# Token-row output products of a two-layer decoder step: who casts each weight tile to its high part

## The chip, the cores and the metric

The program runs on one core of one Trainium2 chip. The metric is the device time of one execution in microseconds (us); the median of three runs of the kernel before is 2091.12 us (2087.57 to 2092.41).

## The reference, cut to what matters

```python
# 1024 prompt tokens and 32 sample tokens (1056 rows), D = 1024, float32
for l in range(2):
    h = rmsnorm(x, pre_g[l]) * (1 + scale) + shift
    ...                              # layer 0: pooling mixer, layer 1: forgetting attention
    out = g @ out_w                  # g: (1056, 2048) in layer 0, (1056, 1024) in layer 1
    x = x + gate * rmsnorm(out, post_g[l])
# after layer 0 two normed copies of x are wanted: rmsnorm(x) for the shared K/V,
# and the modulated h of layer 1
```

The part at issue is the last one of each layer: a product with an output weight, then RMSNorm, gate, residual, and in layer 0 the transposed, normed rows for the next stage.

## The kernel before, in words

The program is six stages with a barrier between them: conditioning, pooling, `stage_token_out(0, ...)`, projections, attention, `stage_token_out(1, ...)`. The two calls of `stage_token_out` are what changes; stage A below is the first (`nk` = 16 tiles of depth, names ending in `_t`), stage B the second (`nk` = 8).

Products keep float32 accuracy by splitting each operand in a high part (a cast to fp32r) and a low part (the operand minus its high part), and adding three products: high by high, high by low, low by high.

Token rows are taken in three groups (`TOKEN_GROUPS`): tiles 0 to 2, 3 to 5, and 6 to 8, the last of 32 rows. For each group TensorE (PE) runs over all `nk` weight tiles, so there are `3 nk` jobs: job j = g*nk + k takes weight tile k (128 by 1024) for group g. A job is 18 matmuls at line 947 (3 token tiles, 3 products, 2 halves of 512 columns). Jobs 0 to 47 in stage A, 0 to 23 in stage B.

The weight ring has two raw buffers (`w_raw`), two high (`w_hi`) and two low (`w_lo`). SyncE (SP) issues the load of tile j once `split` says that job j-2's tile has been split (line 79 is the load). For tile 0 ScalarE (ACT) makes the high part (`split_first_high`, L87) and VectorE (DVE) the low part (L93). For every other tile GpSimd (POOL) does both in `split_weights`: it waits until the raw tile has landed and until PE has finished job j-2 (`used`), casts (L108), then subtracts (L110). PE waits for `split` of job j.

In group 0 the other operand is loaded as well: SP loads `mov` tile k (L906), ACT casts it (L973), DVE subtracts (L1018, semaphore `s_low`). The residual rows `x_in` (3 loads, L921) are queued ahead of one weight tile near the end of each group.

After the last job of a group the norm pieces follow, while PE goes on with the next group. ACT copies half of each result (L982), DVE the other half (L1031); ACT squares and sums (L990), takes the square root (L994); DVE scales and gates (L1045) and adds the residual (L1049, semaphore `s_new`); ACT stores the row from its DMA queue (L999 or L1005). In stage A ACT then squares again (L1002) and takes a second root (L1008), and DVE scales the rows into `x_in` (L1054). These rows are transposed by PE (L795), eight slices `k` for each group. The PE code puts slice k of group g-1 right behind job g*nk + 5 + k:

```python
mm.then_inc(w["used"], 1)
if normed and g and 5 <= k < 5 + KD:
    normed.pe(pe, g - 1, k - 5, x_in, s_xn)
```

For each slice DVE writes two scaled copies (L835, L833, semaphore `full`), ACT casts each to its high part (`normed.act`, L810), and DVE subtracts (L815). Every engine runs its own list in the order written; the order on ACT is the one of the code.

Of the kernel before, what the change touches and what calls it, by code (L numbers as in the profile page):

```python
# [18 lines left out]
ALU = mybir.AluOpType  # L19
ACT = mybir.ActivationFunctionType  # L20
AX_X = mybir.AxisListType.X
F32 = mybir.dt.float32
# [5 lines left out]
KD = D // P  # L28
# [28 lines left out]
RAW = 2  # L57
SPL = 2
# [6 lines left out]
def rows_of(i):  # L65

    return P if i < QB else NS
# [15 lines left out]
def split_first_high(act, w, src):  # L83

    kt = src.shape[1]
    act.wait_ge(w["landed"][0], 16)
    act.copy(w["hi"][:, 0, 0:kt, :], w["raw"][:, 0, 0:kt, :]).then_inc(w["hi_ready"], 1)  # L87
# [9 lines left out]
def split_weights(pool, w, jobs):  # L97

    pool.wait_ge(w["split"], 1)
    for j, src in enumerate(jobs):  # L100
        if j == 0:
            continue
        kt = src.shape[1]
        raw, hi, lo = (w[n][:, j % r, 0:kt, :] for n, r in (("raw", RAW), ("hi", SPL), ("lo", SPL)))
        pool.wait_ge(w["landed"][j % RAW], 16 * (j // RAW + 1))
        if j >= SPL:
            pool.wait_ge(w["used"], j - SPL + 1)
        pool.tensor_copy(hi, raw).then_inc(w["hi_ready"], 1)  # L108
        pool.wait_ge(w["hi_ready"], j + 1)
        pool.tensor_tensor(lo, raw, hi.bitcast(F32), ALU.subtract).then_inc(w["split"], 1)  # L110


def product(pe, w, j, kt, acc, act_hi, act_lo, k0, first=True, last=True, moving_ready=None):
# [21 lines left out]
def build(nc, x_prompt, x_sample, state_pool, cache_k, cache_v, cache_logf, page_table, c_prompt,  # L135
# [97 lines left out]
    def weight_ring(tag, arena):  # L233
        return {
            "raw": arena.take(f"w_raw_{tag}", [P, RAW, KD, P]),
            "hi": arena.take(f"w_hi_{tag}", [P, SPL, KD, P], F32R),
            "lo": arena.take(f"w_lo_{tag}", [P, SPL, KD, P], F32R),
            "landed": [sem(f"w_landed_{tag}{i}") for i in range(RAW)],
            "hi_ready": sem(f"w_hi_ready_{tag}"),
            "split": sem(f"w_split_{tag}"),  # L240
            "used": sem(f"w_used_{tag}"),
        }
# [15 lines left out]
    class NormedTranspose:  # L258
# [45 lines left out]
        def act(self, act):  # L304
            for m, k0, A, B, g, k, n in self.parts(0, len(self.rounds)):
                act.wait_ge(self.full, m + 1)
                act.copy(actH[:, k0 + k, g * BANK:(g + 1) * BANK], self.tmp[:, m % self.TMP, :]).then_inc(self.high, 1)
# [226 lines left out]
    def stage_pooling():  # L534
# [40 lines left out]
        with nc.Block() as block:  # L575
# [5 lines left out]
            @block.gpsimd  # L581
            def _(pool):
                for t in range(HIST):
                    pool.memset(inv[:, t:t + 1], 1.0 / (t + 1)).then_inc(s_inv, 1)
                for i in range(2):
                    pool.memset(U[:, i, 0:HIST], 0.0).then_inc(s_pad, 1)
                    pool.memset(win[:, i, :], 0.0).then_inc(s_pad, 1)
                split_weights(pool, w, jobs)
# [173 lines left out]
    class GroupTranspose:  # L762
# [40 lines left out]
                                  x_tok[0:NS, 2, k * P:(k + 1) * P], ident[0:NS, 0:NS])  # L803
            mm.then_inc(self.turned, 1)

        def act(self, act, g):
            n = self.cols(g).stop - self.cols(g).start
            for m, slot, A, B, k in self.parts(g):
                act.wait_ge(self.full, m + 1)
                act.copy(actH[:, slot, self.cols(g)], self.tmp[:, m % 4, 0:n]).then_inc(self.high, 1)  # L810

# [58 lines left out]
    def stage_token_out(layer, mat, nk, load, x_src, targets):  # L870
# [3 lines left out]
        w = weight_ring(tag, a)  # L874
# [10 lines left out]
        jobs = [mat[k * P:(k + 1) * P, :].rearrange("p (a n) -> p a n", a=KD) for g in TOKEN_GROUPS for k in range(nk)]  # L885
# [8 lines left out]
        normed = GroupTranspose(tag, targets, tmp) if targets else None  # L894
        each = 2 if targets else 1

        with nc.Block() as block:  # L897
            @block.sync
            def _(sp):
                for g, tiles in enumerate(TOKEN_GROUPS):  # L900
                    for k in range(nk):
                        stream_weight(sp, w, g * nk + k, jobs[g * nk + k])
                        if g == 0:
                            if k >= 4:
                                sp.wait_ge(s_low, k - 3)
                            sp.dma_start(mov[:, k % 4], load[k]).then_inc(s_in[k % 4], 16)  # L906
                        if g == 0 and k == 4:
                            sp.dma_start(G[:, 0, :], gate_d[layer, 0:1, :].broadcast_to([P, D])).then_inc(s_g, 16)  # L908
                            sp.dma_start(postg[:, :], post_g[layer:layer + 1, :].broadcast_to([P, D])).then_inc(s_g, 16)  # L909
                            for b in range(NB):  # L910
                                sp.dma_start(G[b * NT:(b + 1) * NT, 1, :],  # L911
                                             gate_d[layer, 1 + b:2 + b, :].broadcast_to([NT, D])).then_inc(s_gs, 16)
                        if k == nk - (1 if g == 0 else 2):
                            if g == 0:
                                sp.wait_ge(s_low, nk)
                            elif normed:
                                sp.wait_ge(normed.turned, g * KD)
                            else:
                                sp.wait_ge(s_new, 3 * g)
                            for i, t in enumerate(tiles):  # L920
                                sp.dma_start(x_in[0:rows_of(t), i, :], x_src(t)).then_inc(s_x[i], 16)  # L921

            @block.gpsimd
            def _(pool):
                split_weights(pool, w, jobs)
                if normed:
                    normed.pool(pool, len(TOKEN_GROUPS) - 1)

# [32 lines left out]
            def finished(eng, g, i):  # L961

                if i < 2:
                    eng.wait_ge(s_y, 2 * g + i + 1)
                else:
                    eng.wait_ge(w["used"], nk * (g + 1))

            @block.scalar
            def _(act):
                split_first_high(act, w, jobs[0])  # L970
                for k in range(nk):
                    act.wait_ge(s_in[k % 4], 16 * (k // 4 + 1))
                    act.copy(actH[:, k, :], mov[:, k % 4]).then_inc(s_high, 1)  # L973
                act.wait_ge(s_init, 1)
                act.wait_ge(s_G, 1)
                for g, tiles in enumerate(TOKEN_GROUPS):
                    if g:
                        act.wait_ge(s_out, 48 * g)
                    for i, t in enumerate(tiles):
                        r, n = rows_of(t), 3 * g + i  # L980
                        finished(act, g, i)
                        act.copy(y[0:r, i, 0:BANK], ps[0:r, 2 * (n % 4), :]).then_inc(s_ya, 1)  # L982
                    for i, t in enumerate(tiles):
                        r, n = rows_of(t), 3 * g + i
                        act.wait_ge(s_ya, n + 1)
                        act.wait_ge(s_yd, n + 1)
                        act.wait_ge(s_ss, n)
                        if normed and n:
                            act.wait_ge(s_ss2, 3 * g)
                        act.activation(junk[0:r, :], y[0:r, i, :], ACT.Square,  # L990
                                       accum_out=ss[0:r, 0, t:t + 1]).then_inc(s_ss, 1)
                    act.wait_ge(s_var, each * g + 1)
                    at = slice(tiles[0], tiles[-1] + 1)
                    act.activation(rstd[:, 0, at], rstd[:, 0, at], ACT.Sqrt).then_inc(s_std, 1)  # L994
                    for i, t in enumerate(tiles):
                        r, n = rows_of(t), 3 * g + i
                        act.wait_ge(s_new, n + 1)
                        if normed:
                            act.dma_start(x1_d[t, 0:r], y[0:r, i, :]).then_inc(s_out, 16)  # L999
                            act.wait_ge(s_ss, 3 * g + 3)  # L1000
                            act.wait_ge(s_ss2, n)
                            act.activation(junk[0:r, :], y[0:r, i, :], ACT.Square,  # L1002
                                           accum_out=ss[0:r, 1, t:t + 1]).then_inc(s_ss2, 1)
                        else:
                            act.dma_start(yp[:, t, :] if t < QB else ys, y[0:r, i, :]).then_inc(s_out, 16)  # L1005
                    if normed:
                        act.wait_ge(s_var, 2 * g + 2)
                        act.activation(rstd[:, 1, at], rstd[:, 1, at], ACT.Sqrt).then_inc(s_std, 1)  # L1008
                        normed.act(act, g)
                act.wait_ge(s_out, 16 * TT)  # L1010

            @block.vector
# [50 lines left out]
    def stage_projections():  # L1063
# [44 lines left out]
        with nc.Block() as block:  # L1108
# [16 lines left out]
            @block.gpsimd  # L1125
            def _(pool):
                split_weights(pool, w, jobs)
# [780 lines left out]
```

## Time and profile before

| | us |
|---|---|
| median of three runs | 2091.12 |
| the profiled execution | 2097.22 |
| its span, first to last instruction | 2095.4 |
| stage A, first load to the next barrier | about 628 to 906 |
| stage B | 1950 to 2095 |
| ACT's one table load of a stage, then a root | 1.28, 0.20 |
| DVE's two operations on a row (L1045, L1049), alone | 1.28 + 1.22 |
| the same beside POOL | 1.55 + 3.28 to 3.41 + 1.95 |
| PE busy, whole span | 1873.7 (89%) |
| POOL busy, whole span | 662.0 (32%) |
| ACT busy, whole span | 517.1 (25%) |

Start times in the trace are counted from the start of the span. A row such as "716.94 1.22 PE L947 ... x2 [6.00 <-POOL w_lo_t L110]" says that two matmuls of line 947 began at 716.94 and ended 1.22 us later, and that PE had been idle for 6.00 us, until POOL's subtraction was done. The granted clock of TensorE is 1.00 at 2.4 GHz and 0.50 at 1.2 GHz; a stretch between is a mean over both.

### The profile page before, as it was taken

Reading aid. Unit: us, or ns where it says so; the run is one execution under the profiler, and the core shown is the slowest. Engines: PE = TensorE matmul, PEld = TensorE weight load, DVE = VectorE, ACT = ScalarE, POOL = GpSimd, SP = SyncE. Lnnn points to the kernel's source line nnn. Section 1 sums busy time; section 2 is a strip of 40 time slices with the busy share of each in tenths; the row PEclk is TensorE's granted clock in tenths of the full one; section 3 lists DMA queues with packets and bytes.
Section 4 is the critical chain, followed back from the end, with each engine's and each line's share of the span. In section 5 each row is a group of like instructions: output and inputs, shape, how many; then the busy total and the mean of one; then the engine's idle time right before and its main releaser. Section 6 shows DMA issues by size and latency. Waiting matters only on the chain. (4 is left out here: it accounts for less than half of the span.)

```text
span 2095.4 us, 31659 instructions
## 1 busy us (share of the span) xinstructions
PE 1873.7 (89%) x12427; PEld 1486.4 (71%) x12427; DVE 858.3 (41%) x1232; ACT 517.1 (25%) x991; POOL 662.0 (32%) x546
## 2 busy tenths in 40 slices
PE   6969999999988898669999999599999999998686
PEld 1239999999986686459999999466555655564464
DVE  0425051432614666632111000377666666562344
ACT  2102010111102212211000011145545554453111
POOL 0123332322227778422222223321111111110475
PEclk9989999999999999879999999789999999998799
DMA  8731221212117544223433322557988898877653
GB/s 276 250 103 43 65 69 59 83 45 82 46 63 258 200 147 134 95 55 110 122 84 84 110 91 84 174 182 266 315 279 303 312 322 274 284 262 274 215 194 132
DMA packets 217238, 343.23 MB, mean 164 GB/s; under 512 B 40689, under 2 KB 141666, under 8 KB 216331
## 3 DMA queue, kind: packets, MB, share of 16 engines
q1 hardware_dynamic: 185299, 295.56, 43.0%
q10 hardware_dynamic: 31664, 45.57, 6.2%
q8 instruction: 100, 1.64, 0.3%
q14 instruction: 47, 0.39, 0.1%
q0 software_dynamic: 128, 0.07, 0.0%
HBM read 295.52 MB, written 45.63 MB: 163 GB/s over the span
## 5 line engine op out<-in xcount | busy, mean ns | idle before, releaser
L122 PE MATMUL ps<-actH,w_hi_a 128*128 128x352 f32 x960 | 210.6, 327 | 3.6 <-DVE w_lo_a L93 3.6
L122 PE MATMUL ps<-actH,w_lo_a 128*128 128x352 f32 x960 | 208.1, 324 | 0.0
L122 PE MATMUL ps<-actL,w_hi_a 128*128 128x352 f32 x960 | 207.5, 324 | 0.0
L947 PE MATMUL ps<-w_hi_t,actH 128*128 128x512 f32 (+1 forms) x432 | 144.4, 416 | 61.4 <-DVE actL L1018 31.1
L110 POOL TENSOR_TENSOR w_lo_t<-w_raw_t,w_hi_t 128x1024 fp32r<-128x1024 f32 x70 | 188.5, 2693 | 5.6
L122 PE MATMUL ps<-actH,w_hi_c 128*128 128x352 f32 x792 | 173.2, 327 | 15.5 <-DVE w_lo_c L93 15.5
L122 PE MATMUL ps<-actH,w_lo_c 128*128 128x352 f32 x792 | 171.2, 324 | 0.0
L122 PE MATMUL ps<-actL,w_hi_c 128*128 128x352 f32 x792 | 170.9, 324 | 0.0
L122 PEld LDWEIGHTS ps<-actH,w_hi_a 128*128 128x128 f32 x960 | 163.5, 190 | 4.1 <-DVE w_lo_a L93 3.9
L122 PEld LDWEIGHTS ps<-actH,w_lo_a 128*128 128x128 f32 x960 | 165.7, 189 | 0.0
L1483 POOL TENSOR_SCALAR diag<-ident,rinv 128x128 f32<-128x128 f32 x128 | 75.9, 605 | 282.3 <-DVE rinv L1759 282.1
L122 PEld LDWEIGHTS ps<-actL,w_hi_a 128*128 128x128 f32 x960 | 163.9, 189 | 0.0
L1564 PE MATMUL ps<-ident,K 128*128 128x128 f32 x1024 | 140.6, 281 | 15.9 <-issue 13.8
L108 POOL CAST w_hi_a<-w_raw_a 128x1024 fp32r<-128x1024 f32 (+1 forms) x47 | 42.1, 896 | 333.5 <-PE ps L122 325.0
L122 PEld LDWEIGHTS ps<-actH,w_hi_c 128*128 128x128 f32 x792 | 134.8, 190 | 15.7 <-DVE w_lo_c L93 15.7
L1829 DVE COPY KT<-ps 128x512 f32<-128x512 f32 x128 | 88.4, 691 | 137.9 <-PE ps L1564 137.5
L947 PEld LDWEIGHTS ps<-w_hi_t,actH 128*128 128x128 f32 (+1 forms) x432 | 75.9, 186 | 93.9 <-POOL w_lo_t L110 42.5
L947 PE MATMUL ps<-w_lo_t,actH 128*128 128x512 f32 (+1 forms) x432 | 137.5, 400 | 0.0
L1564 PEld LDWEIGHTS ps<-ident,K 128*128 128x128 f32 x1024 | 112.9, 142 | 34.3 <-issue 30.2
L947 PE MATMUL ps<-w_hi_t,actL 128*128 128x512 f32 (+1 forms) x432 | 137.2, 399 | 0.0
L122 PEld LDWEIGHTS ps<-actH,w_lo_c 128*128 128x128 f32 x792 | 136.4, 188 | 0.0
L122 PEld LDWEIGHTS ps<-actL,w_hi_c 128*128 128x128 f32 x792 | 134.9, 188 | 0.0
(210 smaller groups left out, 2822.5 us busy)
## 6 DMA issues: line engine op xcount, KB each, us to landing
K<-in_cache_k_dram SPq DMA_DIRECT2D x128, 512.0 KB, 5.9
V<-in_cache_v_dram SPq DMA_DIRECT2D x128, 512.0 KB, 5.2
adaw<-in_ada_w_dram SPq DMA_DIRECT2D x12, 2048.0 KB, 8.7
w_raw_t<-in_a_out_w_dram SPq DMA_DIRECT2D x48, 512.0 KB, 3.6
w_raw_a<-in_a_in_w_dram SPq DMA_DIRECT2D x32, 512.0 KB, 4.1
w_raw_t<-in_b_out_w_dram SPq DMA_DIRECT2D x24, 512.0 KB, 3.8
g_d<-g ACTq DMA_DIRECT2D x16, 528.0 KB, 2.7
mov_t<-g_d SPq DMA_DIRECT2D x16, 528.0 KB, 4.5
```

What stands on the lines that cost most here:

```text
L108: pool.tensor_copy(hi, raw).then_inc(w["hi_ready"], 1)
L110: pool.tensor_tensor(lo, raw, hi.bitcast(F32), ALU.subtract).then_inc(w["split"], 1)
L122: mm = pe.matmul(acc[:, c, 0:CH], wt[:, j % SPL, k, :], act[:, k0 + k, c * CH:(c + 1) * CH], start=first and k == 0 and s == 0, stop=last ...
L947: mm = pe.matmul(ps[0:rows_of(t), 2 * (n % 4) + c, :], act[:, k, at], wt[:, c * BANK:(c + 1) * BANK], start=k == 0 and s == 0, stop=k == n ...
L1483: pool.tensor_scalar(diag[:, R % 2, u, h, :], ident[:, :], rinv[:, R % 2, u, h:h + 1], None, ALU.mult).then_inc(s_diag, 1)
L1564: mm = pe.transpose(ps[:, 6 + c // 4, c % 4 * P:(c % 4 + 1) * P], K[:, t % KR, c * P:(c + 1) * P], ident[:, :])
L1829: dve.tensor_copy(KT[:, s // KG % 2, 4:8, s % KG * P:(s % KG + 1) * P], ps[:, 7, :].rearrange("p (c n) -> p c n", c=4)).then_inc(s_Kd, 1)
```

## The change: what it does

In both token-row stages the high part of every weight tile is cast by ACT, in new helper calls `high(j)` put between ACT's other pieces; POOL only subtracts. In group 0 `high(k+1)` follows the cast of `mov` tile k+1. After that, with J = nk*(g+1), the first job of the next group, the order on ACT is: three copies, `high(J+1)`, three squares, `high(J+2)`, the root, then for each of the three rows its store (and second square) and `high(J+3+i)`. In stage A the second root follows, then for each slice k its casts (`normed.act`, now one slice for a call) and `high(J+6+k)`; then the rest up to `high(J+nk)`. The other stages keep `split_weights`.

```diff
+def split_high(act, w, jobs, j):
+    if j >= len(jobs):
+        return
+    kt = jobs[j].shape[1]
+    act.wait_ge(w["landed"][j % RAW], 16 * (j // RAW + 1))
+    if j >= SPL:
+        act.wait_ge(w["used"], j - SPL + 1)
+    act.copy(w["hi"][:, j % SPL, 0:kt, :], w["raw"][:, j % RAW, 0:kt, :]).then_inc(w["hi_ready"], 1)
+
+def split_low(eng, w, jobs, lo, hi):
+    for j in range(lo, hi):
+        kt = jobs[j].shape[1]
+        eng.wait_ge(w["hi_ready"], j + 1)
+        if j >= SPL:
+            eng.wait_ge(w["used"], j - SPL + 1)
+        eng.tensor_tensor(w["lo"][:, j % SPL, 0:kt, :], w["raw"][:, j % RAW, 0:kt, :],
+                          w["hi"][:, j % SPL, 0:kt, :].bitcast(F32), ALU.subtract).then_inc(w["split"], 1)
...
-        def act(self, act, g):
+        def act(self, act, g, only):
             n = self.cols(g).stop - self.cols(g).start
             for m, slot, A, B, k in self.parts(g):
+                if k != only:
+                    continue
...
             def _(pool):
-                split_weights(pool, w, jobs)
+                pool.wait_ge(w["split"], 1)
+                split_low(pool, w, jobs, 1, len(jobs))
...
             def _(act):
-                split_first_high(act, w, jobs[0])
-                for k in range(nk):
+                def high(j):
+                    split_high(act, w, jobs, j)
+
+                def moving_high(k):
                     act.wait_ge(s_in[k % 4], 16 * (k // 4 + 1))
                     act.copy(actH[:, k, :], mov[:, k % 4]).then_inc(s_high, 1)
+
+                high(0)
+                moving_high(0)
+                for k in range(nk):
+                    if k + 1 < nk:
+                        moving_high(k + 1)
+                    high(k + 1)
...
                         act.copy(y[0:r, i, 0:BANK], ps[0:r, 2 * (n % 4), :]).then_inc(s_ya, 1)
+                    J = nk * (g + 1)
+                    high(J + 1)
...                     # the three squares
+                    high(J + 2)
...                     # the root; for each row: wait s_new, store, second square
+                        high(J + 3 + i)
                     if normed:
                         act.wait_ge(s_var, 2 * g + 2)
                         act.activation(rstd[:, 1, at], rstd[:, 1, at], ACT.Sqrt).then_inc(s_std, 1)
-                        normed.act(act, g)
+                        for k in range(KD):
+                            normed.act(act, g, k)
+                            high(J + 6 + k)
+                    for j in range(J + (6 + KD if normed else 6), J + nk + 1):
+                        high(j)
```

## Rows read from the trace of the kernel before

**Rows 1.** Waits, stage A (625 to 880): total us, times, longest.
```profile
PE ps L947 <- POOL w_lo_t L110: 17.6, 11, 6.0
PE ps L947 <- DVE actL L1018: 16.6, 7, 13.0
```

**Rows 2.** Waits, stage B (1948 to 2096): total us, times, longest.
```profile
PE ps L947 <- POOL w_lo_t L110: 12.6, 9, 5.9
```

**Rows 3.** Instructions on the weight tiles: ns minimum, median, maximum.
```profile
L110 POOL TENSOR_TENSOR w_lo_t<-w_raw_t,w_hi_t x70: 2339/2588/3299, 636.3 to 2073.9; 128x1024 fp32r<-128x1024 f32 x70
L108 POOL CAST w_hi_t<-w_raw_t x70: 1027/1041/2073, 634.3 to 2072.7; 128x1024 fp32r<-128x1024 f32 x70
L87 ACT CAST w_hi_t<-w_raw_t x2: 1044/1044/1044, 631.6 to 1955.0; 128x1024 fp32r<-128x1024 f32 x2
```

**Rows 4.** Timeline, one slice of transposes and its pieces, group 1 of stage A.
```profile
759.16 0.49 PE L795 MATMUL ps<-ident,x_in_t 128*128 128x128 f32 x3
759.41 0.71 PE L947 MATMUL ps<-w_hi_t,actH 128*128 128x512 f32 x2
759.69 0.62 DVE L835 TENSOR_SCALAR tmp_t<-ps,kvg 128x384 f32<-128x384 f32 x1 [0.56 <-PE ps L795]
...
760.34 0.52 ACT L810 CAST actH<-tmp_t 128x384 fp32r<-128x384 f32 x1 [2.75 <-DVE tmp_t L835]
...
760.84 0.67 DVE L833 TENSOR_SCALAR tmp_t<-ps,modA,modB 128x384 f32<-128x384 f32 x1
...
761.54 0.51 ACT L810 CAST actH<-tmp_t 128x384 fp32r<-128x384 f32 x1 [0.68 <-DVE tmp_t L833]
...
763.67 0.49 PE L795 MATMUL ps<-ident,x_in_t 128*128 128x128 f32 x3
```

**Rows 5.** Timeline, PE around three gaps of stage A.
```profile
716.94 1.22 PE L947 MATMUL ps<-w_hi_t,actH 128*128 128x512 f32 x2 [6.00 <-POOL w_lo_t L110]
...
722.85 0.64 PE L947 MATMUL ps<-w_hi_t,actH 128*128 128x512 f32 x2
...
789.96 1.22 PE L947 MATMUL ps<-w_hi_t,actH 128*128 128x512 f32 x2 [4.10 <-POOL w_lo_t L110]
790.97 1.05 PE L947 MATMUL ps<-w_lo_t,actH 128*128 128x512 f32 x2
791.83 1.05 PE L947 MATMUL ps<-w_hi_t,actL 128*128 128x512 f32 x2
...
796.81 0.62 PE L947 MATMUL ps<-w_hi_t,actH 128*128 128x512 f32 x2
...
868.38 0.73 PE L947 MATMUL ps<-w_hi_t,actH 128*128 128x512 f32 x2 [2.39 <-POOL w_lo_t L110]
```

**Rows 6.** Busy time in stretches; behind POOL: granted clock, DMA share, GB/s.
```profile
789.90:796.80 6.90, 6.84 (x18) 5.40 (x19) 1.38 (x2) 1.17 (x2) 3.35 (x3) 0.58 0.54 152
```

**Rows 7.** Timeline, DVE and ACT, norm of group 0 and first and last slice.
```profile
717.39 1.55 DVE L1045 SCALAR_TENSOR_TENSOR y_t<-y_t,rstd_t,G_t 128x1024 f32<-128x1024 f32 x1
...
722.72 1.06 ACT L1002 ACTIVATE junk_t<-y_t 128x1024 f32<-128x1024 f32 x1 [5.58 <-DVE y_t L1049]
...
733.50 4.49 DVE L1054 TENSOR_SCALAR x_in_t<-y_t,rstd_t 128x1024 f32<-128x1024 f32 x3
...
746.25 0.62 DVE L835 TENSOR_SCALAR tmp_t<-ps,kvg 128x384 f32<-128x384 f32 x1 [8.25 <-PE ps L795]
...
777.64 0.62 DVE L835 TENSOR_SCALAR tmp_t<-ps,kvg 128x384 f32<-128x384 f32 x1 [0.57 <-PE ps L795]
```

**Rows 8.** Timeline, SP's DMA issues near the end of group 1.
```profile
777.63 1.28 SPq L921 DMA_DIRECT2D x_in_t<-in_x_prompt_dram  x3
778.95 0.43 SPq L79 DMA_DIRECT2D w_raw_t<-in_a_out_w_dram  x1
```

**Rows 9.** Timeline, one moving tile of group 0, from issue to cast.
```profile
691.93 0.43 SPq L906 DMA_DIRECT2D mov_t<-g_d  x1
...
696.68 1.07 ACT L973 CAST actH<-mov_t 128x1056 fp32r<-128x1056 f32 x1 [2.73 <-DMA mov_t<-g_d]
```

## The prediction

> **What bounds the kernel now.** I read the page first (PE busy 89% of the span), then the table of waits over the two token-row stages, then the timeline, engine by engine. Outside them nothing changes, so only these stages count. In stage A PE waited 17.6 us in 11 places for POOL's subtraction and 16.6 us for the moving operand's low part, 13.0 of it at the start [rows 1]; in stage B 12.6 us in 9 places for POOL [rows 2]. All else is PE's own matmuls. Of A's 17.6, three waits (6.00, 4.10, 2.39, rows 5) follow a weight tile that was late because the residual rows were queued ahead of it, as at 777.63 and 778.95 [rows 8]. What POOL's slowness costs by itself is the rest: 5.1 us in A; in B, less the 5.9 at its group change, at most 6.7. The reader is to see how little there is to win: under 12 us in 2091.
>
> The second thing to see is the room that POOL has. A job lasts 763.67 - 759.41 = 4.26 us [rows 4], and POOL's cast and subtraction take 1.04 + 2.59 = 3.63 us at their medians [rows 3]. They run during the job before, started by the end of the one before that. The split stays hidden only while its first step can start when that job begins.
>
> **The steps moved.** In both stages the cast goes to ACT. Its duration is no matter: 1.044 us on ACT, 1.041 on POOL [rows 3]. What counts is the place in ACT's list.
>
> *The slices (stage A, groups 1 and 2).* ACT's list has the casts of slice k, then `high(J+6+k)`. Slice k is transposed by PE behind job J+5+k, and the next job on PE is J+6+k, which needs that very tile. So the tile can't be cast while job J+5+k runs; the overlap is gone, and all the work stands between two jobs. Worked out from the timeline of one slice [rows 4], counted from the start of the transposes at 759.16:
>
> - transposes, DVE's first scaling, ACT's cast, DVE's second scaling, ACT's second cast, which ends at 761.54 + 0.51 = 762.05: 2.89 us (DVE's short subtraction between the scalings is in it)
> - high part on ACT, 1.04 us, and 0.1 for the two handovers: to 4.03
> - low part on POOL: 2.34 us, the minimum of [rows 3], since DVE has little left to do then; with the handover to PE 6.45 us.
>
> Now PE begins the next job 759.41 - 759.16 = 0.25 us behind the start of the transposes. After the change it is 6.45 us, of which it is idle for about 5.9.
>
> Idle gaps also cost clock. After 6.00 us idle the job took 722.85 - 716.94 = 5.91 us, after 4.10 us it took 796.81 - 789.96 = 6.85 [rows 5], with a granted clock of 0.58 over that job [rows 6], so most of it at 1.2 GHz, in place of 4.26. After 2.39 us the first pair took 0.73 us and not 1.22, so the clock had held [rows 5]. Gaps of 5.9 us lie beside the first two; I take their mean, 6.4 us for a job.
>
> For one group: slices now follow each other at (777.64 - 746.25) / 7 = 4.48 us [rows 7]; after the change at 6.45 + 6.4 = 12.85. Seven such steps cost 7 x 8.37 = 58.6. Behind the eighth slice the job starts 6.45 - 0.25 = 6.2 later and lasts 6.4 - 4.26 = 2.1 more. Together 66.9, and 133.8 for the two groups (16 jobs).
>
> *What the slowness hides.* The residual rows and the weight tile behind them are issued at the last slice [rows 8]. The tile of job 31 came 4.10 us late, and the job ran 2.6 us long for it. With jobs 29 and 30 moved back it has landed and is split in time: -6.7. The 2.39 us in group 2 goes too: -2.4 [rows 5].
>
> *The norm pieces.* `high(J+1)` and `high(J+2)` wait for jobs J-1 and J, and hold up the squares and the root queued behind them on ACT, then DVE, which waits for the root. At the first group change tile J lands late for the same DMA as now, and ACT waits for it ahead of its copies (2 us later than now, when PE is idle anyway, and before its second token tile needs the freed bank). DVE's first scaling, at 717.39 [rows 7], moves to about 725.7: 722.85 for job J's end, 1.1 cast, 1.5 table load and root, 0.3 handover. Its two operations take 2.5 us alone and about 5 beside POOL (durations in the table of the profile section), so the first row is done at about 729; ACT stores and squares it (1.7), casts `high(J+3)` (1.05), POOL subtracts (2.4 to 3.3): job J+3 starts at 734 to 735 in place of 733.0, after a gap of about 3 us. The clock may or may not fall in it. The next two rows follow at a job's pace or faster and hold up little. The second scaling now done at 733.50 + 4.49 has 8.25 us of slack before the slices begin [rows 7], so it costs nothing; that cover would be gone if the rows came 8 us late. Sum: +2 in group 1, +1.5 in group 2 where the root waits less; both ends 0 and +6. ACT's stores are held back as well, but nobody waits for them before the next group change.
>
> *Group 0.* The cast of tile k+1 now stands behind the cast of `mov` k+1, which lands later than the weight. From SP's issue to ACT's start is 4.75 us here [rows 9], so a turn of the ring is 0.4 issue of the weight + 4.75 + 1.07 + 1.04 + 0.1 + 2.4 = 9.8 us for two jobs, 4.9 each. Now it is a job's 4.26 and a share of the waits for the moving operand (16.6 - 13.0 = 3.6 over 15 jobs, rows 1) and of those for POOL, about 4.7. Over some ten jobs that are paced so: +2 us, bounds -2 (POOL, free of the cast, wins the small gaps) and +4.
>
> *Stage B.* It has no slices and no second square. Group 0, as above, +0.5; the gaps of 0.4 to 0.9 us at POOL's slow casts are won or handed to the waits for the rows; I take 0, bounds -4 and +4.
>
> **Sum.** 133.8 - 6.7 - 2.4 + 2 + 1.5 + 2 + 0 = +130.2 us. On the profiled execution's span, 2095.4, that is 2225.6; it ran 6.1 us above the median of the runs, so on the median 2091.12 + 130.2 = 2221 us, 6.2% slower.
>
> **The page against the trace.** POOL's cast takes 1.04 us as a rule and 2.07 at most [rows 3], the long ones beside DVE's work. The Trainium skill ("SBUF — State Buffer", section Who interferes with whom) says that GpSimd and VectorE share a port pair that one locks against the other, and that ScalarE never waits on anyone. By that rule alone moving the cast off POOL is a gain, the first rival below. Repeated idle gaps speak the other way: rows 5 shows the job after each long gap slowed. The Trainium skill ("TensorE: Matmul & The Clock Gate", section HAM oscillation — how this bites in real kernels) describes a loop whose every tile starts at the low clock because PE waits between tiles; the trace agrees for the two long gaps.
>
> **Rivals.**
> 1. *Faster: the split gets shorter.* The cast is never slowed by DVE, POOL has 2.4 us a job in place of 3.6, and the waits behind slow casts vanish: -11.8 at most, 2079 us. For it: rows 1 to 3. It decides if `high(J+6+k)` can start before job J+5+k ends; ACT's list forbids that, unless I misread which slice stands behind which job. 2 in 100.
> 2. *The clock holds* in gaps of 5.9 us: 16 x (6.4 - 4.26) = 34 less, 2187 us. Against it: both gaps of 4.10 and 6.00 lowered it. 6 in 100.
> 3. *The clock never comes back within a job.* Two matmuls at the low level take 791.83 - 790.97 = 0.86 us [rows 5], a job 9 x 0.86 = 7.7: 16 x 1.3 = 21 more, 2242 us. For it: it is seldom busy for long; against: both jobs of rows 5 regained it. 12 in 100.
> 4. *The norm pieces stall too.* If DVE's rows come no faster than the (733.50 - 717.39) / 3 = 5.4 us that they take now [rows 7], jobs J+3 to J+5 each wait and the clock falls in those gaps: 3 to 4 us more in each of four group changes, 2235 us. 8 in 100.
>
> **How the numbers follow.** The forecast, the sum above, has 72 in 100: 2221, and with a job between 5.9 and 6.85 us and the small terms at their bounds 2207 to 2236. The range takes in rival 4 and most of 3: 2200 to 2246. 0.2% (4 us) is about what a measurement of this kernel can tell from none. Faster 0.02, same 0.01, slower 0.97.
>
> **What would show it.** In the profile after: in stage A PE idle before 16 jobs for about 5.9 us each, released by POOL's L110 counterpart, in the sum about 95 us more; between transposes and that job the chain DVE, ACT, DVE, ACT, ACT's weight cast, POOL, one behind the other; slices 12 to 13.5 us apart; granted clock about 0.7 over the slices; no wait before jobs 31 and 47 of stage A; stage B within 4 us of before. I am wrong if PE goes from slice to slice in under 6 us, or if the job after a gap lasts under 5 us.

## The result and the profile after

The changed kernel takes 2225.32 us (median of 4 runs, 2223.53 to 2231.52) against 2090.9 before (4 runs); the ratio is 1.065, 95% interval 1.0626 to 1.0675. The forecast was 2221. The profiled execution of the changed kernel ran 2231.52 us, its span is 2229.8, 134.4 more than before. A few executions of the kernels below ran far longer than the others of the same kernel; ratios and intervals leave them out.

The page, section 1 and the first two groups of section 5. Line 972 is the product matmul (L947 before), line 131 POOL's subtraction (L110), line 121 the weight cast, now on ACT. In the timelines, L817 is a slice's transposes (L795), L859 and L857 are DVE's scalings (L835, L833), L839 its subtraction (L815), L834 ACT's casts (L810).

```profile
PE 1915.3 (86%) x12427; PEld 1515.5 (68%) x12427; DVE 795.8 (36%) x1232; ACT 584.4 (26%) x1061; POOL 566.9 (25%) x476
...
L972 PE MATMUL ps<-w_hi_t,actH 128*128 128x512 f32 (+1 forms) x432 | 159.7, 455 | 153.0 <-POOL w_lo_t L131 127.8
L131 POOL TENSOR_TENSOR w_lo_t<-w_raw_t,w_hi_t 128x1024 fp32r<-128x1024 f32 x70 | 177.6, 2541 | 388.1 <-ACT w_hi_t L121 387.8
```

POOL and DVE both do less work than before, as the change intends, and POOL's mean subtraction fell from 2693 to 2541 ns. Yet PE waits for POOL 127.8 us over the two stages where it waited 17.6 + 12.6 [rows 1, 2]. POOL for its part waited 387.8 us for ACT's cast. An engine that is less busy need not be done earlier.

The table of waits, stage A after (625 to 1016), beside [rows 1]:

```profile
ACT actH L834 <- DVE tmp_t L859: 156.0, 16, 10.6
DVE tmp_t L859 <- PE ps L817: 151.3, 16, 11.0
...
PE ps L972 <- POOL w_lo_t L131: 111.1, 27, 6.2
```

ACT waits for DVE's scaling, DVE for PE's transposes (L817), PE for POOL; with POOL's wait for ACT the ring is closed, and in the slices no work runs beside it. The timeline of one slice shows it; without the product matmuls, which are on PE alone, it answers to [rows 4]:

```profile
763.35 0.49 PE L817 MATMUL ps<-ident,x_in_t 128*128 128x128 f32 x3
763.88 0.62 DVE L859 TENSOR_SCALAR tmp_t<-ps,kvg 128x384 f32<-128x384 f32 x1 [10.21 <-PE ps L817]
...
764.53 0.51 ACT L834 CAST actH<-tmp_t 128x384 fp32r<-128x384 f32 x1 [9.93 <-DVE tmp_t L859]
764.88 0.67 DVE L857 TENSOR_SCALAR tmp_t<-ps,modA,modB 128x384 f32<-128x384 f32 x1
...
765.58 0.51 ACT L834 CAST actH<-tmp_t 128x384 fp32r<-128x384 f32 x1 [0.54 <-DVE tmp_t L857]
766.00 1.04 ACT L121 CAST w_hi_t<-w_raw_t 128x1024 fp32r<-128x1024 f32 x1
767.12 2.34 POOL L131 TENSOR_TENSOR w_lo_t<-w_raw_t,w_hi_t 128x1024 fp32r<-128x1024 f32 x1 [10.10 <-ACT w_hi_t L121]
...
769.51 1.22 PE L972 MATMUL ps<-w_hi_t,actH 128*128 128x512 f32 x2 [5.67 <-POOL w_lo_t L131]
```

From the transposes to the next job it is 769.51 - 763.35 = 6.16 us, where it was 0.25. PE idles 5.67 of them (5.20 at the first slice of each group). The cast itself takes 1.04 us and starts at once when its turn comes; it is its turn that is late.

PE's timeline over the eight slices of group 1 (first and last, and the three marks behind them: jobs 29, 30 and 32):

```profile
751.38 0.49 PE L817 MATMUL ps<-ident,x_in_t 128*128 128x128 f32 x3
...
757.08 1.22 PE L972 MATMUL ps<-w_hi_t,actH 128*128 128x512 f32 x2 [5.20 <-POOL w_lo_t L131]
...
844.34 1.22 PE L972 MATMUL ps<-w_hi_t,actH 128*128 128x512 f32 x2 [5.67 <-POOL w_lo_t L131]
...
851.29 0.62 PE L972 MATMUL ps<-w_hi_t,actH 128*128 128x512 f32 x2
...
859.59 0.62 PE L972 MATMUL ps<-w_hi_t,actH 128*128 128x512 f32 x2
```

The slices are (844.34 - 757.08) / 7 = 12.47 us apart, 4.48 before [rows 7]. Less the chain of 6.16, a job lasts 6.31 us on average. In the stretches of the slices the granted clock, the number behind POOL's, is 0.77 and 0.75, where about 0.7 was forecast:

```profile
757.00:856.00 99.00, 59.23 (x186) 45.86 (x187) 15.52 (x29) 16.13 (x24) 21.11 (x10) 0.77 0.19 64
896.00:990.00 94.00, 53.82 (x160) 37.45 (x161) 15.51 (x29) 14.73 (x22) 19.13 (x9) 0.75 0.18 58
```

### The profile page after: what moved, and what is told of

The parts are those of the page before. It is cut to its first block and busy times, and to the rows that moved or that the text cites. A ratio compares the mean times of both kernels' runs of the same rounds, so it can differ in the third digit from the quotient of the medians.

```text
span 2229.8 us, 31727 instructions
## 1 busy us (share of the span) xinstructions
PE 1915.3 (86%) x12427; PEld 1515.5 (68%) x12427; DVE 795.8 (36%) x1232; ACT 584.4 (26%) x1061; POOL 566.9 (25%) x476
## 5 line engine op out<-in xcount | busy, mean ns | idle before, releaser
L972 PE MATMUL ps<-w_hi_t,actH 128*128 128x512 f32 (+1 forms) x432 | 159.7, 455 | 153.0 <-POOL w_lo_t L131 127.8
L131 POOL TENSOR_TENSOR w_lo_t<-w_raw_t,w_hi_t 128x1024 fp32r<-128x1024 f32 x70 | 177.6, 2541 | 388.1 <-ACT w_hi_t L121 387.8
L972 PEld LDWEIGHTS ps<-w_hi_t,actH 128*128 128x128 f32 (+1 forms) x432 | 86.5, 210 | 190.1 <-POOL w_lo_t L131 143.6
L972 PE MATMUL ps<-w_lo_t,actH 128*128 128x512 f32 (+1 forms) x432 | 151.5, 435 | 0.0
L972 PE MATMUL ps<-w_hi_t,actL 128*128 128x512 f32 (+1 forms) x432 | 149.8, 431 | 0.0
```

Source lines behind the costliest of these rows:

```text
L131: eng.tensor_tensor(w["lo"][:, j % SPL, 0:kt, :], w["raw"][:, j % RAW, 0:kt, :], w["hi"][:, j % SPL, 0:kt, :].bitcast(F32), ALU.subtract). ...
L972: mm = pe.matmul(ps[0:rows_of(t), 2 * (n % 4) + c, :], act[:, k, at], wt[:, c * BANK:(c + 1) * BANK], start=k == 0 and s == 0, stop=k == n ...
```

## The experiments

The kernel before, run beside each experiment, took 2094 to 2095 us, and 2090.9 beside the changed kernel. Ratios are to the kernel before. A plain difference between an experiment's median and the changed kernel's is therefore 3 to 4 us too small; where it matters, the difference of the two losses is given as well.

**The cast one place earlier.** The slices' weight cast ahead of the same slice's casts:

```diff
                         for k in range(KD):
-                            normed.act(act, g, k)
                             high(J + 6 + k)
+                            normed.act(act, g, k)
```

> Edit: in the slice loop the weight cast for tile J+6+k stands ahead of the two casts of slice k. Theory (the order on ACT makes the split of job J+6+k wait for the slice before it): the cast of tile J+7+k now still stands behind slice k's casts, so the split begins about 2.5 us after job J+6+k began and ends 6.2 us after the slice's transposes, against a job that ends 4.5 us after them: PE idle 1.5 to 2.5 us a job, clock kept at 2.4 GHz. 16 x 2 = 32 us over the kernel before, about 2125 us (2112 to 2135). Rival (ACT as the caster is slow in itself, or the other pieces cost most of the 134 us): above 2190 us.

Measured: 2117.13 us, 1.0104 (1.0069 to 1.0140). The long waits are gone, short ones have come in their place, as PE's timeline of this kernel shows:

```profile
756.98 0.49 PE L817 MATMUL ps<-ident,x_in_t 128*128 128x128 f32 x3
...
758.25 0.74 PE L972 MATMUL ps<-w_hi_t,actH 128*128 128x512 f32 x2 [0.78 <-POOL w_lo_t L131]
762.53 0.49 PE L817 MATMUL ps<-ident,x_in_t 128*128 128x128 f32 x3
763.21 0.73 PE L972 MATMUL ps<-w_hi_t,actH 128*128 128x512 f32 x2 [0.19 <-POOL w_lo_t L131]
767.43 0.49 PE L817 MATMUL ps<-ident,x_in_t 128*128 128x128 f32 x3
```

From the transposes to the start of the job behind the next slice it is 763.21 - 756.98 = 6.23 us, the chain as expected. But two slices take 767.43 - 756.98 = 10.45 us in place of 9.0, so a job loses about 0.75 and not the 1.5 to 2.5 expected: the wait of 0.78 is followed by one of only 0.19, since one chain and one job (6.2 + 4.3) serve two jobs. The total, 23 us by the difference of the medians, is under the theory's 32 but within its range of 2112 to 2135, and far from the rival's. The slices hold only about half of it: 16 times 0.75 is 12, and the next experiment, without waits in the slices, still shows 12.5. So the total fell in the range although the loss of a job was set too high, since the loss outside the slices was left out.

**Two places earlier.** J+6 behind the second root, J+7+k ahead of slice k:

```diff
+                        high(J + 6)
                         for k in range(KD):
+                            high(J + 7 + k)
                             normed.act(act, g, k)
-                            high(J + 6 + k)
...
-                    for j in range(J + (6 + KD if normed else 6), J + nk + 1):
+                    for j in range(J + (7 + KD if normed else 6), J + nk + 1):
```

> Edit: tile J+6 is cast right behind the second root, and tile J+7+k ahead of slice k's casts. Theory: all 16 long waits go and the clock stays up; what is left of the change is the norm pieces, group 0 and stage B: +3 to +14 us on the kernel before, 2094 to 2105 us. Rival (the slices aren't the cause): 2190 us or more. Also possible by the first rival of the prediction: below 2087, if ACT's cast is a gain once its place is right.

Measured: 2106.53 us, 1.0056 (1.0038 to 1.0074), a little above the range. The order of two pieces in ACT's list takes back 2225.3 - 2106.5 = 118.8 us; by the losses it is 134.4 - 12.5 = 122. In the timeline the weight cast starts 0.25 us behind the transposes, and PE goes on:

```profile
760.15 0.49 PE L817 MATMUL ps<-ident,x_in_t 128*128 128x128 f32 x3
760.39 0.71 PE L972 MATMUL ps<-w_hi_t,actH 128*128 128x512 f32 x2
760.40 1.05 ACT L121 CAST w_hi_t<-w_raw_t 128x1024 fp32r<-128x1024 f32 x1 [2.01 <-PE ps L972]
...
761.53 2.49 POOL L131 TENSOR_TENSOR w_lo_t<-w_raw_t,w_hi_t 128x1024 fp32r<-128x1024 f32 x1 [2.02 <-ACT w_hi_t L121]
```

**POOL casts the slices' tiles again.** The same part undone from the other side:

```diff
+                for j in range(1, len(jobs)):
+                    if normed and j > nk and 6 <= j % nk < 6 + KD:
+                        pool.wait_ge(w["landed"][j % RAW], 16 * (j // RAW + 1))
+                        pool.wait_ge(w["used"], j - SPL + 1)
+                        pool.tensor_copy(w["hi"][:, j % SPL, :, :], w["raw"][:, j % RAW, :, :]).then_inc(w["hi_ready"], 1)
+                    split_low(pool, w, jobs, j, j + 1)
...
                         for k in range(KD):
                             normed.act(act, g, k)
-                            high(J + 6 + k)
+                        if J < len(jobs):
+                            act.wait_ge(w["split"], J + 6 + KD)
```

> Edit to the changed kernel: POOL casts tiles J+6 to J+13 of stage A itself (16 tiles of 70), as before the change; ACT casts all others in the places of the change. Theory: this undoes the slices alone; 2094 to 2105 us, the same as with the casts two ahead. Rival (the norm pieces, group 0 or stage B carry a large part): 2120 us or more.

Measured: 2107.73 us, 1.0057 (1.0037 to 1.0077), 2.7 above the range and the same as two places earlier. So it does not matter who casts these 16 tiles; the place among the slices' pieces made the loss.

**One group only.** Two places earlier in group 2's slices, the order of the change in group 1's (`high` for tile J+6 and for the last tile is placed to fit; these lines are not shown):

```diff
...
                         for k in range(KD):
+                            if g:
+                                high(J + 7 + k)
                             normed.act(act, g, k)
+                            if not g:
+                                high(J + 6 + k)
...
```

> Edit to the kernel with the casts two ahead: the slices of group 1 keep the order of the change, those of group 2 the mended one. Theory (each of the 16 jobs pays the same, about 8 us, on its own): half of the difference between 2225 and 2106.5, that is 2166 us (2158 to 2174). If the loss were set by something shared, such as DMA or a clock state that the first group starts: not half.

Measured: 2164.23 us (2 runs), 57.7 above the kernel with both groups mended and 61.1 under the changed one, as expected. Each group pays its half, so the loss is not set by something that the two share.

**Between the two casts of a slice.**

```diff
                 act.copy(actH[:, slot, self.cols(g)], self.tmp[:, m % 4, 0:n]).then_inc(self.high, 1)
+                if between is not None and m % 2 == 0:
+                    between()
...
-                            normed.act(act, g, k)
-                            high(J + 6 + k)
+                            normed.act(act, g, k, lambda: high(J + 6 + k))
```

> Edit to the changed kernel: in each slice the weight cast stands between ACT's two casts of the slice, not behind both. Theory (the steps of a slice stand one behind the other between two jobs, 6.16 us from transposes to the next job in the trace of the changed kernel): one DVE scaling's wait and one ACT cast, about 1.0 us, leave the chain; PE waits 4.6 to 4.8 in place of 5.67 before each of 16 jobs; 16 x 1.0 = 16 us less, 2209 us (2203 to 2215) with the clock as it is. Rival (the time goes with the count of waits, or with the clock alone): 2225, within 4.

Measured: 2212.97 us, 12.4 under the changed kernel (its own runs 2203.28 to 2217.42). The wait before each job is 1.05 us shorter, which would be 16.8 in all. The losses differ by 134.4 - 117.7 = 16.7, and the ratio's interval (1.0540 to 1.0586) lies under that of the changed kernel (1.0626 to 1.0675). The time is inside the range. PE's timeline:

```profile
768.69 1.22 PE L974 MATMUL ps<-w_hi_t,actH 128*128 128x512 f32 x2 [4.62 <-POOL w_lo_t L131]
```

**The clock alone.** PE does 24 small matmuls behind each slice's transposes, into a bank that nobody reads:

```diff
                             normed.pe(pe, g - 1, k - 5, x_in, s_xn)
+                            pe.wait_ge(normed.full, len(targets) * ((g - 1) * KD + k - 5))
+                            for _ in range(24):
+                                pe.matmul(ps[:, normed.bank(g - 1, k - 4), 3 * P:4 * P], ident[:, :], ident[:, :],
+                                          start=True, stop=True)
```

> Edit to the changed kernel: PE does 24 small matmuls of ident by ident, 128 columns each, behind each slice's transposes, into a bank that nobody reads; they fill the idle time and delay nothing if they take under 5.6 us. The result is not touched. Theory: a part of the loss is the clock. If the small matmuls fill most of the gap, the 16 jobs last 4.2 to 4.3 us in place of the 6.2 measured (slices 10.5 apart, not 12.5): about 31 us less than the changed kernel, 2194 us (2185 to 2205). If the low clock came from something else than PE's idling: 2225, unchanged. If they fill only half of the gap and the clock still falls: also near 2225.

Measured: 2191.81 us, 1.0466 (1.0444 to 1.0488), inside the range. The small matmuls (48 in the trace for 24 in the code) fill the gap but for 0.32 us, the chain beside them is unchanged, and the granted clock over one slice and its job is 1.00 (timeline, then the stretch):

```profile
771.60 0.49 PE L817 MATMUL ps<-ident,x_in_t 128*128 128x128 f32 x3
771.93 5.52 PE L982 MATMUL ps<-ident 128*128 128x128 f32 x48
777.77 0.50 PE L972 MATMUL ps<-w_hi_t,actH 128*128 128x512 f32 x1 [0.32 <-POOL w_lo_t L131]
```

```profile
762.50:773.00 10.50, 10.18 (x72) 9.13 (x71) 2.17 (x5) 2.00 (x4) 2.35 (x1) 1.00 0.18 51
```

Slices are about 10.4 us apart in place of 12.47. Useless work makes the changed kernel 33.5 us faster (36.7 by the losses): that is the clock's share. The rest of what the slices cost, 118.8 - 33.5 = 85.3 us, is the waiting itself. It agrees with the chain: 16 x (6.16 - 0.25) = 94.6, less the 6.7 and 2.4 us of other waits that it hid.

**The rows' casts early.** On top of two places earlier, for what is left of the loss:

```diff
-                    high(J + 2)
...
                     act.activation(rstd[:, 0, at], rstd[:, 0, at], ACT.Sqrt).then_inc(s_std, 1)
+                    high(J + 2)
...
+                        high(J + 3 + i)
                         act.wait_ge(s_new, n + 1)
...
-                        high(J + 3 + i)
```

> Edit to the kernel with the casts two ahead (2106.5 us measured): the cast of J+3+i stands ahead of the wait for row i in place of behind its second square, and that of J+2 behind the first root in place of ahead of it. Theory (what is left of the loss sits in the norm pieces): the waits of 3.60, 3.63 and 3.77 us in stage A and 2.42, 2.61 us in stage B before jobs J+3 shrink to under 1 us, and jobs that ran cold behind them run at full clock: 10 to 14 us less, 2093 to 2097 us. Rival (these waits would only be handed to a later weight tile's landing, or the norm then comes too late for the slices): 2103 us or more.

Measured: 2098.88 us, 1.0015 (0.9998 to 1.0033), 7.7 less than without. The wait before job 19 (3.60 us) shrank to 0.20. That before job 35 (3.77) is gone, with 0.97 before job 34 and 0.56 before job 36 in its place. Stage A's matmuls span 237.7 us in place of 244.6. The wait of 3.63 us was wrongly on my list: it is job 31's, for a weight tile behind residual rows, and stayed (3.58). Stage B got no shorter (125.4 after 125.6). So the gain is less than the 10 to 14 expected, and 2098.88 lies above the range of 2093 to 2097 but under the rival's.

**Group 0's order.** On top of two places earlier, whose lines are not shown:

```diff
+                    high(k + 1)
                     if k + 1 < nk:
                         moving_high(k + 1)
-                    high(k + 1)
```

> Edit to the kernel with the casts two ahead: in group 0 the weight cast k+1 stands ahead of the cast of moving tile k+1, which lands later. Theory (group 0 turns in 4.75 us a job in place of 4.6 since the weight cast waits for the moving tile's landing): 3 to 4 us less in stage A and 1 less in stage B, about 2102 us. Rival (the turn is set by the ring of two raw buffers and their landing whatever ACT's order): 2106, unchanged. It could also lose, if the moving cast, now held back until job k-1 is done, makes its low part late: above 2110.

Measured: 2105.06 us, 1.0041 (1.0021 to 1.0062), 3 us less than without by the ratios (1.0041 against 1.0056), inside the noise, so the time does not decide between the accounts. The traces show a part of the theory: group 0, from the first matmul to job 16, takes 82.5 us in place of 84.5, where 3 to 4 less were expected; over the whole of stage A, 244.1 against 244.6, nothing of it is left. In group 0 POOL's subtraction is no longer late, but the moving operand's is, by about 0.75 us at every second job. DVE's subtraction of the moving tile, in the changed kernel and then in this one:

```profile
689.92 1.26 DVE L1060 TENSOR_TENSOR actL<-mov_t,actH 128x1056 fp32r<-128x1056 f32 x1 [3.18 <-ACT actH L1000]
694.94 1.26 DVE L1060 TENSOR_TENSOR actL<-mov_t,actH 128x1056 fp32r<-128x1056 f32 x1 [3.76 <-ACT actH L1000]
```

```profile
686.95 2.59 DVE L1061 TENSOR_TENSOR actL<-mov_t,actH 128x1056 fp32r<-128x1056 f32 x1 [1.54 <-ACT actH L1000]
692.12 2.58 DVE L1061 TENSOR_TENSOR actL<-mov_t,actH 128x1056 fp32r<-128x1056 f32 x1 [2.59 <-ACT actH L1000]
```

With the casts swapped, DVE's and POOL's subtractions fall on each other, and DVE's takes 2.6 us in place of 1.26. That takes back a part of what ACT's order gives.

**Both, and the first group change.** Besides the two edits, tile J is cast behind the three copies and J+1 behind the squares at the first group change:

```diff
                     J = nk * (g + 1)
-                    high(J + 1)
+                    high(J if g == 0 else J + 1)
...
+                    if g == 0:
+                        high(J + 1)
                     act.wait_ge(s_var, each * g + 1)
```

> Both edits together, and at the first group change the cast of J behind the three copies and that of J+1 behind the squares. If the parts add: 2088 to 2093 us, level with the kernel before (2091 to 2094). If taking the cast off POOL is a gain once ACT's order is right (first rival of the prediction): under 2087, down to 2079. If something in the cast on ACT costs in any order: 2098 or more.

Measured: 2098.98 us, 1.0017 (0.9996 to 1.0038): no gain on the rows' casts alone. By the times written down it falls in the last branch, a cost in any order, but at its edge; the kernel before ran at 2095 beside it and the interval includes no difference, so that a cost remains isn't shown. The gain, the second branch, did not come.

**Stage B alone.** In stage A POOL casts as before:

```diff
+        def on_act(j):
+            return j == 0 or layer == 1
...
```

In this and the next experiment POOL's list makes the cast of every tile for which `on_act` is false, as before the change, and `high` passes it over; those lines are not shown.

> The change in stage B alone; in stage A POOL casts as before. Theory from the traces (stage B's matmuls took 125.2 us after the change and 121.95 before, and no slices are there): 2 to 4 us slower than the kernel before, ratio 1.001 to 1.002. If stage B were a gain by itself (no cast slowed by DVE): ratio under 1.000. If it costs more than the trace shows: over 1.004.

Measured: 2098.7 us, 1.0020 (1.0006 to 1.0034), 4 us slower by the ratio, 1 to 7 by its interval. The expected 2 to 4 fits.

**A mix.** ACT casts only in groups 1 and 2 of stage A, in the mended order:

```diff
+        def on_act(j):
+            return j == 0 or (layer == 0 and j > nk)
...
```

> Best guess at a version that beats both: ACT casts only in groups 1 and 2 of stage A, two ahead in the slices and with the rows' casts early; POOL casts in group 0 and in stage B as before. From the traces: stage A from job 16 on took 153.2 us so ordered and 155.9 before; all else is as before. Expected 2 to 4 us under the kernel before, ratio 0.998 to 0.999, at the edge of what can be told. If the cast's place on POOL costs nothing: ratio 1.000.

Measured: 2094.84 us, 0.9989 (0.9973 to 1.0006). By its trace, stage A's matmuls span 234.8 us against 237.4; the interval does not exclude no change. No version was shown to beat the kernel before.

## Why the prediction was right, step by step

The marks of PE's timeline let each term be measured: the first matmul of a stage, jobs 16, 30 and 32, the first transposes of each group (before: 635.43, 716.94, 745.72, 781.61, 796.81, 825.72; after: 633.11, 718.43, 751.38, 851.29, 859.59, 890.79), and the last matmul of stage A (872.80 before, 999.68 after).

| term | forecast | measured |
|---|---|---|
| group 0 and the first group change of A (to job 16) | +2 | 85.32 - 81.51 = +3.8 |
| norm pieces, group 1 (job 16 to first transposes) | +2 | 32.95 - 28.78 = +4.2 |
| slices, group 1 (to job 30) | +66.9 | 99.91 - 35.89 = +64.0 |
| jobs 30 and 31 | -6.7 | 8.30 - 15.20 = -6.9 |
| norm pieces, group 2 (job 32 to first transposes) | +1.5 | 31.20 - 28.91 = +2.3 |
| slices, group 2, to the last matmul | +66.9 - 2.4 | 108.89 - 47.08 = +61.8 |
| stage B, first to last matmul | 0 | 125.21 - 121.95 = +3.3 |
| sum | +130.2 | +132.5 |

*The slices* carry 64.0 - 6.9 + 61.8 = 118.9 of the 134.4 us by the marks, and 118.8 to 122 by the experiments. That it is the place in ACT's list, and neither ACT as the caster nor the cast's length, is shown by three kernels: one moves the casts (two places earlier), one gives them back to POOL, both take the whole part away; and a step taken out of the chain takes out its own time. *The chain* was 6.16 us, 6.45 forecast, and PE idles 89.8 us in the 16 gaps, about 95 forecast. About half of the difference is DVE's short subtraction between its scalings, 0.69 us in the slice of [rows 4] and 0.55 in the changed kernel, where POOL is idle:

```profile
760.23 0.69 DVE L815 TENSOR_TENSOR actL<-tmp_t,actH 128x384 fp32r<-128x384 f32 x1
...
764.41 0.55 DVE L839 TENSOR_TENSOR actL<-tmp_t,actH 128x384 fp32r<-128x384 f32 x1
```

*The job after the gap* was 6.31 us, 6.4 forecast from two rows.

*The clock* fell in all 16 gaps (the first two matmuls of each job take 1.22 us) and came back within each job. Rival 2 (it holds, 34 us less) did not happen, and the filled gaps show that its price was right: 33.5 us. Rival 3 (it never comes back) did not happen either.

*The hidden waits* went as forecast: jobs 30 to 32 follow each other without a stop.

*The small terms* came out larger, +13.6 together (3.8, 4.2, 2.3 and 3.3) against +5.5. Each is read from one trace of either kernel, and a single term is not sharp: the same stage B took 123.5 to 130.4 us in seven traces with the change's casts in it. The sum is borne out by the 12.5 us that two places earlier still loses. This is where rival 4 was partly right: its 12 to 16 us more were about 8, and only job J+3 waited, not J+3 to J+5. The first wait behind a row's store and square took 3.58 us where I had counted about 3, and the clock, which I had left open, fell in it. DVE's first scaling was late by ACT's cast of J+2, as worked out. The profile of ACT at that place:

```profile
725.47 1.05 ACT L121 CAST w_hi_t<-w_raw_t 128x1024 fp32r<-128x1024 f32 x1 [3.43 <-PE ps L972]
726.54 1.28 ACT L1031 ACT_TABLE_LOAD   x1
727.83 0.20 ACT L1031 ACTIVATE rstd_t<-rstd_t 128x3 f32<-128x3 f32 x1
731.37 0.33 ACTq L1036 DMA_DIRECT2D x_d<-y_t  x1
731.80 1.06 ACT L1039 ACTIVATE junk_t<-y_t 128x1024 f32<-128x1024 f32 x1 [3.77 <-DVE y_t L1091]
...
732.86 1.03 ACT L121 CAST w_hi_t<-w_raw_t 128x1024 fp32r<-128x1024 f32 x1
```

ACT stands 3.43 us for PE with the root queued behind, which is done at 728.03, 9.6 us after job 16's start; before the change DVE's scaling, which waits for the root, began 0.45 us after that start [rows 5, 7]. The row, and the weight cast put behind it, are late by as much. In stage B I took 0 with bounds of 4: the wins at POOL's slow casts did not pay for the waits at the rows.

*The nearness of the total* is in part luck. The slices were put about 5.6 us too high (131.4 with the 2.4 taken off, against 125.8) and the small terms about 8 too low, so that the two errors cancel to 2.3. The low end of the forecast's inner range, 2207, does not come out of its bounds either: 16 x 0.5, 3.5, 4 and 4 us below 2221 give about 2202. The range as stated holds it.

*Rival 1* (a gain of up to 11.8 us) had its mechanism: POOL's subtraction and DVE's work both got shorter. It gave nothing even with every order mended (1.0017, 1.0015, 0.9989), since those lengths were hidden already: of the 17.6 us that PE waits for POOL in stage A before the change, 12.5 stand behind a weight tile that landed late [rows 1, 5, 8].

What is left open: which of group 0 and the norm pieces holds the 4 us that the version with the rows' casts early still shows; its interval reaches to no change.

## What to carry to other kernels

When work is moved to another engine, write down its new neighbours in that engine's list, and for each ask which instruction of the bound engine must be over before it can run. If that instruction stands directly ahead of the one that needs the moved work, the overlap is zero, however short the work is; the same call two places up costs nothing. And a wait on the bound engine costs more than its length where the granted clock falls in it: here 85 us of waiting brought 34 us of slower matmuls.

## What the runs showed of the hardware

The length of a gap alone did not tell what TensorE's clock does. Before job 47, the last of stage A, PE did the same work and then idled 2.39 us in the kernel before, 2.50 with the casts two places earlier, and 2.40 in the version with both edits and the other order at the first group change. In the first two the job ran at 2.4 GHz throughout (granted clock 1.00 in the kernel before, [rows 5] has its start), in the third at 1.2 GHz from its first matmul (granted clock 0.51 over 3.5 us):

```profile
864.60 1.22 PE L972 MATMUL ps<-w_hi_t,actH 128*128 128x512 f32 x2 [2.40 <-POOL w_lo_t L131]
865.62 1.05 PE L972 MATMUL ps<-w_lo_t,actH 128*128 128x512 f32 x2
```

Nor does a first matmul at full speed show that the clock held. In the changed kernel the gap of 3.58 us before job 19 was followed by the low clock within the first pair of matmuls. That of 3.79 us before job 35 was followed by one pair at 2.4 GHz, and then by about 3 us at 1.2 GHz:

```profile
737.25 0.97 PE L972 MATMUL ps<-w_hi_t,actH 128*128 128x512 f32 x2 [3.58 <-POOL w_lo_t L131]
738.01 1.05 PE L972 MATMUL ps<-w_lo_t,actH 128*128 128x512 f32 x2
...
876.67 0.72 PE L972 MATMUL ps<-w_hi_t,actH 128*128 128x512 f32 x2 [3.79 <-POOL w_lo_t L131]
877.23 0.80 PE L972 MATMUL ps<-w_lo_t,actH 128*128 128x512 f32 x2
877.83 1.06 PE L972 MATMUL ps<-w_hi_t,actL 128*128 128x512 f32 x2
...
881.11 0.62 PE L972 MATMUL ps<-w_hi_t,actH 128*32 128x512 f32 x2
```

So the prediction's reading of the gap of 2.39 us, that the clock had held, is right for that gap and is no rule for gaps of its length. The sixteen gaps of 5.2 us and more in the changed kernel's slices all lowered it.

DVE's subtraction of two SBUF tiles took 1.26 us where POOL's began 1.0 us behind it (POOL's then took 2.5). In group 0's mended order it began 0.93 us behind POOL's, took 2.58 and was done 1.1 us after it, while POOL's kept its 2.4:

```profile
691.19 2.40 POOL L131 TENSOR_TENSOR w_lo_t<-w_raw_t,w_hi_t 128x1024 fp32r<-128x1024 f32 x1 [2.77 <-ACT w_hi_t L121]
```

Taking the cast off POOL did not remove this contention: two subtractions can still meet.
